# A two-layer transformer kernel on one core: a permuted order for the overflow turns of the experts

**Profiler page.** One profiled execution on the slowest core, in us unless ns is written; L12 is line 12 of the kernel. 1 busy time (PEld: TensorE's weight loads), 2 busy tenths in 40 slices (PEclk: granted clock), 3 DMA queues, 4 the chain that ended last, 5 costly groups with the idle time before them and its releaser, 6 DMA issues. The chain is left out here.

```text
span 3419.3 us, 51720 instructions
## 1 busy us (share of the span) xinstructions
PE 3145.6 (92%) x22119; PEld 2143.3 (63%) x22119; DVE 1496.3 (44%) x2449; ACT 806.7 (24%) x1132; POOL 635.1 (19%) x580
## 2 busy tenths in 40 slices
PE   7988999999778879999994999989999999989999
PEld 3765343434247553434431898788699898788698
DVE  1434332233354243233324655674444555774454
ACT  1221111111012111111110434522232434522232
POOL 3520333333155012333331000020000000020000
PEclk9978999999988889999997999889999999999999
DMA  8625999999966469999997653200554553201552
GB/s 291 245 91 222 399 382 389 390 378 387 365 237 223 159 238 402 379 378 383 385 385 292 212 173 135 78 30 29 200 205 148 204 173 122 94 27 43 205 186 87
DMA packets 305358, 799.19 MB, mean 234 GB/s; under 512 B 57038, under 2 KB 155876, under 8 KB 251244
## 3 DMA queue, kind: packets, MB, share of 16 engines
q1 hardware_dynamic: 245804, 727.16, 56.3%
q0 software_dynamic: 58784, 66.64, 5.9%
q10 hardware_dynamic: 544, 2.10, 0.2%
HBM read 988.60 MB, written 53.48 MB: 305 GB/s over the span
## 5 line engine op out<-in xcount | busy, mean ns | idle before, releaser
L808 PE MATMUL f_bank<-f_ringA,f_arena 128*64 128x512 f32 x3072 | 685.1, 599 | 17.4 <-DMA f_ringA<-in_w_up,f_chosen 15.1
L808 PEld LDWEIGHTS f_bank<-f_ringA,f_arena 128*64 128x64 f32 x3072 | 216.1, 138 | 406.2 <-issue 405.0
L2134 PE MATMUL s_bank<-s_hT_parts,s_highA_parts 128*128 128x256 f32 x1344 | 380.8, 283 | 0.0
L2134 PE MATMUL s_bank<-s_hT_high_parts,s_highA_parts 128*128 128x256 f32 x1344 | 380.7, 283 | 0.0
L2134 PE MATMUL s_bank<-s_hT_high_parts,s_ringA_parts 128*128 128x256 f32 x1344 | 380.6, 283 | 0.0
L829 PE MATMUL f_bank<-f_ringB,f_arena 128*64 128x512 f32 x1536 | 346.2, 592 | 2.1 <-DVE f_arena L1595 2.1
L1580 DVE TENSOR_TENSOR f_arena<-f_arena,f_bank 128x256 f32<-128x256 f32 x96 | 58.6, 610 | 591.8 <-ACT f_arena L1190 591.8
L1111 ACT ACTIVATE f_arena<-f_bank 128x512 f32<-128x512 f32 (+1 forms) x266 | 144.7, 583 | 611.2 <-PE f_bank L789 273.4
L2134 PEld LDWEIGHTS s_bank<-s_hT_high_parts,s_highA_parts 128*128 128x128 f32 x1344 | 258.5, 192 | 1.4
L2134 PEld LDWEIGHTS s_bank<-s_hT_parts,s_highA_parts 128*128 128x128 f32 x1344 | 258.4, 192 | 1.4
L2134 PEld LDWEIGHTS s_bank<-s_hT_high_parts,s_ringA_parts 128*128 128x128 f32 x1344 | 258.3, 192 | 0.0
(11 more groups left out here) (415 smaller groups left out, 5146.3 us busy)
## 6 DMA issues: line engine op xcount, KB each, us to landing
f_ringA<-in_w_gate SPq DMA_DIRECT2D x128, 1024.0 KB
f_ringA<-in_w_up SPq DMA_DIRECT2D x128, 1024.0 KB
f_ringB<-in_w_down SPq DMA_DIRECT2D x128, 1024.0 KB
s_ringA<-in_ffn_in SPq DMA_DIRECT2D x88, 1024.0 KB, 7.7
f_ringA<-in_w_ada SPq DMA_DIRECT2D x46, 1024.0 KB, 13.1
s_arena<-in_ffn_out SPq DMA_DIRECT2D x44, 1024.0 KB, 6.4
s_ringA<-in_w_in SPq DMA_DIRECT2D x40, 1024.0 KB, 6.1
f_ringA<-in_w_in SPq DMA_DIRECT2D x28, 1024.0 KB, 13.4
```

The source lines that it names most:

```text
L808: last = mm(ps[j * CAP:(j + 1) * CAP, :].rearrange("p (h c) -> p h c", h=2), picked[:, b % 2, k, j * CAP:(j + 1) * CAP], gu[j][:, :, k, :] ...
L2134: last = mm(ps[:, t * S:(t + 1) * S], parts_of(wx[:, k, cs_]), parts_of(hx[:, k, :]), start=(k == 0 and x == 0), stop=(k == DT - 1 and x = ...
```

**Old kernel.**

| what | value |
|---|---|
| time, median of three runs | 3414.82 us (3414.48 to 3416.91) |
| span of the profiled execution | 3419.3 us |
| TensorE busy | 3145.6 us (92%) |
| mean granted TensorE clock | 0.949 |
| DMA, mean over the span | 234 GB/s |
| software DMA queue, 340 to 960 us (experts of layer one) | 25.09 MB |
| software DMA queue, 1260 to 1880 us (experts of layer two) | 27.65 MB |

**Reference program.**

```python
def moe_ffn(h, router_w, router_bias, w_gate, w_up, w_down, ws_gate, ws_up, ws_down):
    ...
    _, eidx = lax.top_k(jnp.where(emask, sel, -jnp.inf), TOP_K)
    ...
    def run_block(args):
        e, toks, ws = args
        xb = x_pad[toks]
        hb = jax.nn.silu(xb @ w_gate[e]) * (xb @ w_up[e])
        return (hb @ w_down[e]) * ws[:, None]
    ...
    return (routed + shared).reshape(B, S, D)
```

**Patch.** The constant row that is compared with the running number of an expert's overflow turns no longer counts 0 to 31 along the 32 columns. Overflow turn i (i below 16) now stands in the first column of overflow pair `pair_order[i]`, and turn 16 + i in the second column of that pair. Overflow pair x is pair 3x + 2 of the stage: turns 0, 1, 2, 3, 4 stood in pairs 2, 2, 5, 5, 8, and stand now in pairs 11, 23, 35, 17, 29.

```diff
     moe[:, 0:CAP] = np.arange(1, CAP + 1)
-    moe[:, 64:96] = np.arange(SPILL_COLS)
+    pair_order = [3, 7, 11, 5, 9, 13, 4, 6, 8, 10, 12, 2, 14, 1, 0, 15]
+    assert sorted(pair_order) == list(range(SPILL_COLS // 2))
+    for i, x in enumerate(pair_order):
+        moe[:, 64 + 2 * x] = i
+        moe[:, 64 + 2 * x + 1] = SPILL_COLS // 2 + i
     e = np.arange(E)
```

**Outcome.** Slower: a run takes 0.77% more time than it did.

The changed kernel takes 3440.97 us (median of four runs, 3439.95 to 3442.24) against 3414.65 us for the kernel before, timed again beside it (median of four); the ratio is 1.0077, with a 95% interval from 1.0061 to 1.0092. It is slower by 26 us, outside the forecast range.

A forecast was written before the change was run, and what follows sets the result against it. The prediction took TensorE to bound the expert stage. It set 20.8 us won at the first overflow pairs against 8 us for seven moved turns, net 12.5 us less, and forecast 3402 us, range 3394 to 3419.

The forecast's parts named there:

- TensorE sets the time: Expert stage, mid-stage: TensorE is busy for all 40.00 us of a stretch and its work does not change, only its waits.
- The waits at the first overflow pairs: Pairs 2 and 5, both layers: 17.4 us idle ahead of L808 plus 1.35 and 2.08, all gone, 20.8 us.
- spare bandwidth: Mid-stage: 389 GB/s moved against 405 in the fullest stretch, so about 16 GB/s spare, 1.4 us of transfer in three pairs.
- the twelve pairs up to the next turn: Mid-stage, after a moved turn: twelve pairs win back some 5.6 us of its 7.8 us transfer.
- the ring: Weight buffer of two pairs' depth: claimed to hide most of what the twelve pairs do not win back of a turn.
- 1.2 us a turn: Cost allowed for each turn moved to pairs 11, 23, 35 or 17; 8 us for seven.
- the slower matmuls after a wait: Matmuls at pair 5 at a lower clock, 8.44 and 9.17 us against 7.09: 1.35 and 2.08 us counted as won.
- The strongest case against me: Mid-stage: no real spare bandwidth, each lone turn stalls 5.3 to 7.6 us, about 45 against 21 won; 3439 us; slower 0.14.

**Why the prediction was wrong.**

**The main cause.** The middle of the expert stage has next to no DMA capacity to spare, and the change moved the overflow turns there, out of the stretch that has most. With no overflow weights fetched the kernel takes 3394.3 us, and its DMA engines are busy at a share of 0.97 to 1.00 in mid-stage even so. Over that floor, seven turns (22.01 MB) cost 20.1 us of the two expert stages where they stood before and 47.4 us where they stand now, 6.8 us a turn: 4.6 us of waiting and 2.0 us of matmuls that run slower after a wait (the rest in small groups). A turn's 3.15 MB take 7.6 us at the 416 GB/s of a full stretch, so about 4.6 of 7.6 us show as waiting; that 6.8 lies so near 7.6 is partly chance. With static down weights thinned by 3 MB ahead of each of pairs 11, 17, 23 and 35 the fetches in those pairs, issued at the same time as in the changed kernel, cost nothing, which settles that it is the room beside them and not a slow or late fetch.

**What bounds the stage.** "TensorE sets the time" was read from a stretch with TensorE busy for 40.00 of 40.00 us. That was half of the truth: the DMA share beside it, the mean busy share of the 16 DMA engines, was 0.99. Both were at their limit there, and it was the beginning of the stage (share 0.64 in two windows of layer one once the early fetches are gone) that had room. Between 345 and 400 us the kernel before moved 5.97 + 8.34 + 8.32 = 22.6 MB and the changed one 3.57 + 7.64 + 4.70 = 15.9 MB: 6.7 MB of room, two turns, in layer one left unused. Layer two is alike: 23.8 MB from 1260 to 1320 us before, 19.0 MB from 1280 to 1340 us after, where that layer starts 18 us later. The costs before fit this: layer one's three turns cost 5.4 us over the floor and layer two's four 14.7, as if two were free in each layer and each further one paid 5 to 7 us (an estimate).

**What the change wins.** The waits at the first overflow pairs were priced at 20.8 us in both layers. The mechanism was right, and so was the total: before, the kernel stands 20.1 us over the floor, and the early waits did go. That the numbers agree so well has some luck in it: the 17.4 us of idle time in that sum hold 2.2 us that stay without any fetch, and the slower matmuls at pair 2 of layer two (8.44 us after a wait of 4.04 us, so 1.35 us) were left out.

**What the change costs: the step that failed.** I took the rate of the fullest stretch (405 GB/s) less the rate of mid-stage (389 GB/s) for spare bandwidth, let the twelve pairs up to the next turn win back 5.6 of the 7.8 us of a turn, let the ring hide most of the rest, and allowed 1.2 us a turn. Measured: 6.8 us. What was won back and hidden is about 3.0 us a turn (7.6 less the 4.6 of waiting), not 6.6, and the 2.0 us of slower matmuls had no term. The room of twelve pairs cannot help a fetch that is needed before they have passed: at pair 11 the gate and up weights were issued from 453.6 us on and TensorE was ready for them at 470.3 us, 16.7 us later, less than one and a half pairs (11.8 us each). The rate did rise under the load, to 416 GB/s over the 26 us around pair 11, but that is only some 0.7 MB above 389 GB/s, of the turn's 3.15 MB. A DMA share of 0.99 stood beside the 389 GB/s; I used the one column and not the other. The ring could not hide the rest: the last fetch of pair 11 landed 17.8 us after its issue, and with 3 MB less traffic all of them within 10.6 us.

**The clock.** I counted the slower matmuls after a wait as won back, but not as part of what each new wait costs. Against the kernel before, 9.4 of the 26.2 us lost are longer matmuls (busy time of gate, up and down: 692.8 + 347.9 against 685.1 + 346.2 us), which follow the longer waits: the granted clock stood at 0.54 and 0.61 in the first 4 us after the wait at pair 11, and at 1.00 behind that.

**The other side.** The strongest case against me, that each lone turn stalls in mid-stage as one did at pair 5 and the time is 3439 us, came true to 2 us (3440.97). I gave 14% to the kernel getting slower by over 0.2%. A stretch at a DMA share of 0.99 should have made that the likeliest case. That the size came out so near is partly luck: its price was read at pair 5, where a lone turn waits in layer one and two turns share the pair in layer two, and at pair 23 of layer one it was static weights that waited (1.44 and 2.69 us) and not the lone turn.

**What was not the cause.** One turn a pair instead of two is not the reason: one turn a pair at pairs 2, 5, 8 and 11 takes 3418.72 us, and two turns a pair from pair 11 on take 3439.18 us. Nor does the loss need the empty column beside a lone turn, though TensorE's waits at the lone turns ended with the fetch of the empty column, which moves no weights, and not with the turn's own (at pair 11 the turn's gate and up weights had landed at 470.2 us, the empty column's last fetch at 475.3): with both columns filled in layer two, the four turns still cost 23.2 us over the floor there, against 25.9 us. Whether leaving out the empty fetch would spare part of the cost, or only move the waits to static weights, no run shows. Why single early turns are still some 4 us over the kernel before by the medians, where the stages of the profiled runs differ by about 1 us, stays open.

**What to carry to other kernels.**

Before moving a transfer, look at the DMA share of the stretch that it goes to, not at whether the compute engine waits there now; at a share of 0.97 to 1.00 each added turn of 7.6 us of transfer cost 6.8 us here, whatever the GB/s of another stretch. Count spare room only up to the time when the data is needed. Transfers that come on top of a steady stream belong where the stream itself has a hole, here the beginning of the stage, with its share of 0.64. A floor run without the disputed transfers gives the most that any placement can win, here 20 us of 3415. And look which of several transfers a wait ends with: here it was one that moves no weights.

**What the runs showed of the hardware.**

Fetches issued by GpSimd and loads issued by SyncE slow each other: in the changed kernel a fetch came late, and so did static down weights (2.69 us ahead of the down matmuls of pair 21). The Trainium skill, "DMA: Bandwidth & Descriptors", section "Issuing engines are not separate DMA queues", says that all of them run on the same 16 engines and interleave; this trace agrees, by landing times of the same fetches of up to 17.8 us against 10.6 us with 3 MB less beside them.

A fetch whose rows are all out of range moves no weights, but it is not done at once: in the run without overflow weights such fetches landed 6.7 to 10.4 us after their issue (440 to 470 us), and the last one of pair 11 in the changed kernel, issued behind the turn's own, after 17.8 us.

The DMA view of the changed kernel from 450 to 476 us:

```profile
DMA packets 2135, 10.82 MB, mean 416 GB/s; under 512 B 736, under 2 KB 736, under 8 KB 896
## 3 DMA queue, kind: packets, MB, share of 16 engines
q1 hardware_dynamic: 1103, 8.00, 74.2%
q0 software_dynamic: 1029, 2.79, 27.2%
```

Two queues share 416 GB/s over 26 us. The same page of the Trainium skill, section "Where 436 GB/s comes from", says that transfers from HBM are bound at about 358 GB/s for a core and the fabric at 435; here a lone core stands above the first and under the second, so for this kernel the measured rate counts and not the first figure.

Of the granted clock, the windows of the changed kernel after the wait of 5.17 us at pair 11 (same columns as above):

```profile
470.00:475.00 5.00, 0.26 (x4) 0.18 (x2) 1.56 (x7) 0.83 (x2) 3.73 (x4) 1.00 1.02 408
475.00:477.00 2.00, 1.56 (x4) 0.59 (x6) 0.00 (x0) 0.00 (x0) 0.00 (x0) 0.54 1.01 408
477.00:479.00 2.00, 2.00 (x8) 0.69 (x6) 0.00 (x0) 0.00 (x0) 0.00 (x0) 0.61 1.02 414
479.00:481.00 2.00, 2.00 (x12) 0.75 (x10) 0.00 (x0) 0.00 (x0) 0.00 (x0) 1.00 1.03 424
```

After the wait TensorE began at nearly half of its clock (0.54, the 1.2 GHz level) and stood at 1.00, the 2.4 GHz level, from 479 us on, which cost 8.62 − 7.09 = 1.5 us; after the waits of 1.44 and 1.42 us in the same layer the matmuls took their usual 7.09 us. So the long wait cost more than its own length, and those short ones did not. The loss does not simply grow with the wait: at pair 17 of layer two, after 2.78 us, L808 took 10.00 us, 2.9 us more than usual.
